# Seven products instead of eight in more slots of the up projection, and another order of the work on VectorE

**Profiler page.** One profiled execution on the slowest core, in us unless ns is written; L12 is line 12 of the kernel. 1 busy time (PEld: TensorE's weight loads), 2 busy tenths in 40 slices (PEclk: granted clock), 3 DMA queues, 4 the chain that ended last, 5 costly groups with the idle time before them and its releaser, 6 DMA issues.

```text
span 2972.0 us, 58833 instructions
## 1 busy us (share of the span) xinstructions
PE 2805.1 (94%) x22823; PEld 2229.6 (75%) x22823; DVE 1486.1 (50%) x3081; ACT 1069.7 (36%) x3237; POOL 563.1 (19%) x703
## 2 busy tenths in 40 slices
PE   7999989999988899999999899999998999999998
PEld 4778758897765567898766778768896679857888
DVE  7554447632343317662642454317645874446761
ACT  2234334422432214431655444224422134324431
POOL 0013110063222200044100221110061003210044
PEclk9999999999999999999999997699999999999999
DMA  5420124344222313443433003434441430123442
GB/s 153 157 64 6 43 65 142 128 137 114 70 79 80 106 58 119 136 132 108 141 102 105 6 15 113 128 104 141 130 137 58 134 114 5 24 54 127 131 127 82
DMA packets 356657, 287.84 MB, mean 97 GB/s; under 512 B 74700, under 2 KB 352764, under 8 KB 355996
## 3 DMA queue, kind: packets, MB, share of 16 engines
q1 hardware_dynamic: 337456, 267.03, 29.3%
q10 hardware_dynamic: 14828, 14.93, 1.5%
q0 software_dynamic: 4096, 2.11, 0.4%
HBM read 263.29 MB, written 20.73 MB: 96 GB/s over the span
## 4 chain that ended last, share of the span: by engine, by line
PE 86%; DVE 6%; issue 2%; ACT 2%; SPq 1%; DMA 1%; POOL 1%; ACTq 0%; POOLq 0%; DVEq 0%
PE bank L358 84%; SPq L2929 1%; DMA arena<-cache_mla_latent 1%; PE bank L3103 1%; POOL arena L1627 1%; PE bank L3126 0%; DVE h L1966 0%; DVE post_scaled L471 0%; DVE x L474 0%; PE bank L1579 0%; DVE small L1398 0%; DVE arena L1514 0%; DVE arena L1516 0%; DVE h L1965 0%; DVE h L453 0%
## 5 line engine op out<-in xcount | busy, mean ns | idle before, releaser
L358 PE MATMUL bank<-h,weights 128*128 128x320 f32 (+2 forms) x3152 | 796.0, 411 | 17.8 <-ACT h L440 17.8
L358 PEld LDWEIGHTS bank<-h,weights 128*128 128x128 f32 (+1 forms) x3152 | 572.1, 190 | 230.1 <-issue 32.1
L358 PE MATMUL bank<-arena,weights 128*128 128x320 f32 (+5 forms) x3088 | 672.5, 378 | 14.8 <-DVE arena L1516 6.8
L358 PE MATMUL bank<-arena 128*128 128x160 f32 (+7 forms) x5074 | 663.2, 294 | 9.7 <-DVE arena L2728 5.1
L358 PEld LDWEIGHTS bank<-arena,weights 128*128 128x128 f32 (+2 forms) x3088 | 508.7, 189 | 161.8 <-issue 27.5
L358 PEld LDWEIGHTS bank<-arena 128*128 128x128 f32 (+2 forms) x5074 | 566.3, 176 | 35.9 <-issue 10.8
L1627 POOL TENSOR_TENSOR arena<-arena,consts 128x256 f32<-128x256 f32 x162 | 118.8, 738 | 765.9 <-DVE arena L1954 450.2
L551 POOL TENSOR_TENSOR arena<-weights 128x512 f32<-128x512 f32 (+1 forms) x48 | 59.1, 1231 | 727.3 <-DMA weights<-ffn_w_down 632.0
L358 PE MATMUL bank<-h,arena 64*64 64x64 f32 (+3 forms) x2944 | 165.4, 229 | 12.2 <-POOL arena L1627 10.4
L358 PEld LDWEIGHTS bank<-h,arena 64*64 64x64 f32 (+1 forms) x2944 | 143.0, 141 | 18.0 <-POOL arena L1627 14.1
L874 DVE SCALAR_TENSOR_TENSOR arena<-arena,params 128x336 f32<-128x336 f32 x176 | 108.0, 614 | 65.8 <-ACT arena L734 56.9
(11 more groups left out here) (366 smaller groups left out, 3756.5 us busy)
## 6 DMA issues: line engine op xcount, KB each, us to landing
weights<-ffn_w_up SPq DMA_DIRECT2D x88, 1024.0 KB, 5.1
weights<-ffn_w_down SPq DMA_DIRECT2D x32, 1024.0 KB, 5.4
weights<-rw_wrkv SPq DMA_DIRECT2D x24, 1024.0 KB, 5.3
weights<-gdn_w_in SPq DMA_DIRECT2D x24, 1024.0 KB, 5.4
arena<-cache_mla_latent SPq DMA_DIRECT2D x128, 128.0 KB, 2.3
weights<-ffn_w_down SPq DMA_DIRECT2D x16, 768.0 KB, 5.0
weights<-rw_wo SPq DMA_DIRECT2D x8, 1024.0 KB, 5.3
weights<-gdn_wo SPq DMA_DIRECT2D x8, 1024.0 KB, 5.7
```

The source lines that it names most:

```text
L358: return pe.matmul(out, lhsT, rhs, start=first, stop=last, skip_group_check=True)
```

**Old kernel.**

| | before |
|---|---|
| median of three runs | 2973.45 us (2968.43 to 2973.81) |
| the profiled execution's own time, and its span | 2973.65 us, 2972.0 us |
| mean granted TensorE clock | 0.970 |
| TensorE matmul busy, share of the span | 2805.1 us, 94% |
| VectorE busy | 1486.1 us, 50% |
| ScalarE busy | 1069.7 us, 36% |
| 450 to 630 us (nearly all of the first layer's up stage): matmul, VectorE, ScalarE busy of 180.00 us | 179.99, 130.11, 83.52 us |
| one gate on VectorE (L855, L859, L861), mean ns of each | 562, 467, 267 |

**Task.**

```python
def causal_conv(x, buf, w):
    K = w.shape[0]
    T = x.shape[1]
    xp = jnp.concatenate([buf.astype(x.dtype), x], axis=1)
    y = xp[:, 0:T] * w[0]
    for j in range(1, K):
        y = y + xp[:, j:j + T] * w[j]
    return y, xp[:, T:]

def conv_ffn(x, buf, p, l):
    u, buf_new = causal_conv(x @ p['ffn_w_up'][l], buf, p['ffn_conv_w'][l])
    u = u + p['ffn_conv_b'][l]
    return (jax.nn.silu(u[..., :D_FF]) * u[..., D_FF:]) @ p['ffn_w_down'][l], buf_new
```

**Patch.** The fast slots of a layer were 4, 6, 8, ..., 20 (nine). They are now all slots from 4 to 21 but 7, 11, 15 and 19 (fourteen). Buffers and waits that counted two slots back now count one or two fast slots back. In VectorE's loop the difference U2 goes ahead of both convolutions, and c12 and c21 go ahead of the next slot's weight sums and the gates, which go last but for the mixes.

```diff
-        FASTS = range(4, 21, 2)
+        FASTS = [s for s in range(4, 22) if s % 4 != 3]
+        fast_index = {s: i for i, s in enumerate(FASTS)}
+
+        def fast_behind(l, s, n):
+
+            i = fast_index[s] - n
+            return slot_key(l, FASTS[i]) if i >= 0 else None
+
...
-                    if s - 4 in FASTS:
-                        act.wait_ge(*at("u2", slot_key(l, s - 4)))
-                    act.activation(S1C[s // 2 % 2], of(("fa", key))[:, 0:HN], ACT.Copy).then_inc(*to("s1c", key))
+                    if fast_behind(l, s, 2):
+                        act.wait_ge(*at("u2", fast_behind(l, s, 2)))
+                    act.activation(S1C[fast_index[s] % 2], of(("fa", key))[:, 0:HN], ACT.Copy).then_inc(*to("s1c", key))
...
-                conv(2 * s - 2)
                 if key:
                     fb, fc, fd = (of((name, key)) for name in ("fb", "fc", "fd"))
-                    if s - 2 in FASTS:
-                        dve.wait_ge(*at("c21", slot_key(l, s - 2)))
+                    if fast_behind(l, s, 1):
+                        dve.wait_ge(*at("c21", fast_behind(l, s, 1)))
                     dve.wait_ge(*at("m6", key))
                     dve.wait_ge(*at("s1c", key))
-                    dve.tensor_tensor(U2, fb[:, 0:HN], S1C[s // 2 % 2], ALU.subtract).then_inc(*to("u2", key))
-                conv(2 * s - 1)
+                    dve.tensor_tensor(U2, fb[:, 0:HN], S1C[fast_index[s] % 2], ALU.subtract).then_inc(*to("u2", key))
+                conv(2 * s - 2)
                 if key:
                     dve.wait_ge(*at("m5", key))
                     dve.wait_ge(*at("u2", key))
-                    if s - 2 in FASTS:
-                        dve.wait_ge(*at("c12", slot_key(l, s - 2)))
                     dve.tensor_tensor(TT, fc[:, 0:HN], U2, ALU.add).then_inc(*to("tt", key))
                     dve.wait_ge(*at("m7", key))
                     dve.wait_ge(*at("tt", key))
                     last_half(2 * s + 1, "c22", key, fd, TT, ALU.add)
+                conv(2 * s - 1)
+                if key:
+                    dve.wait_ge(*at("m3", key))
+                    last_half(2 * s, "c12", key, fb[:, HN:NT], TT, ALU.subtract)
+                    dve.wait_ge(*at("m4", key))
+                    dve.tensor_tensor(XP[:, (2 * s + 1) % 4, 2:2 + HN], fd[:, 0:HN], U2, ALU.add).then_inc(*to("c21", key))
                 if s + 1 in FASTS:
                     half_sums(dve, slot_key(l, s + 1), DVE_SUM)
                 if s % 2 == 0:
                     gate(s - 2)
                     gate(s - 1)
-                if key:
-                    dve.wait_ge(*at("m3", key))
-                    last_half(2 * s, "c12", key, fb[:, HN:NT], TT, ALU.subtract)
-                    dve.wait_ge(*at("m4", key))
-                    dve.tensor_tensor(XP[:, (2 * s + 1) % 4, 2:2 + HN], fd[:, 0:HN], U2, ALU.add).then_inc(*to("c21", key))
```

**Forecast.** TensorE was taken to set the up stages' time, with a new VectorE chain stalling it between neighbouring fast slots. 2973.5 - 20.5 (matmul) + 29 (stalls) + 30 (mixes, middle slots) = about 3012 us, taken as 3010, range 2984 to 3030.

**Effect.** The edit cost 1.9% of the run time.

The changed kernel takes 3026.97 us (median of four runs, 3023.95 to 3034.61). Beside runs of the kernel before on the same chip the ratio is 1.0191, with a 95% interval of 1.0171 to 1.0210: it is 1.9% slower. The profiled execution took 3026.41 us, its span is 3024.5 us, and the granted clock is 0.966 (0.970 before).

The account below looks back on a forecast made before the run.

Parts of the forecast that it names:

- Five more fast slots a layer save 20.5 us of matmul time: Up stages, TensorE: five more seven-product slots in each of four layers take away 20 x 1.02 = 20.5 us.
- A wait of about 0.8 us between neighbouring fast slots: m4 to c21, two weight sums, then m6: about 1.9 us against 1.09 us of m1; 36 stalls, 29 us.
- Gates and mixes delay U2 and c22 by about 2 us behind the even slots with mixes: Behind three even slots with mixes a layer, m3 and m4 wait about 2 us more, 24 us in all.
- The 6 us put down on top for middle slots: In the middle slot of three neighbouring fast slots, late differences add some 6 us.
- the price of the last neighbour: Slot 21 behind slot 20: no price of its own, counted among the 36 stalls of about 0.8 us and the mix waits.
- The sum: Whole kernel: 2973.5 - 20.5 + 29 + 30 = about 3012 us, taken as 3010 us.
- The strongest way to the other side: VectorE's queue runs ahead, sums and differences come in time, the whole gain stays: 2953 us; faster by over 0.2%: 0.10.

**Why the prediction was right in its direction and short in its size.**

The kernel became 53 us slower; 37 us slower (3010 us) had been forecast. The main cause is the place of the next slot's weight sums on VectorE: behind c21, which waits for the last product of the running slot, while the next slot's second product needs them. Putting the sums alone ahead of c12 and c21 again took 34.7 us out of slots 4 to 20 of the four layers (575.4 to 540.7 us). The second cause is that slot 21, the last one, became fast: with slot 21 alone made plain, the end of the stages (from the start of slot 21 to the tail transposes behind the first down slot, four layers together) took 118.1 us as before, not 142.1 us.

- **Five more fast slots a layer save 20.5 us of matmul time: right.** With sums, mixes and GpSimd moved, slots 4 to 20 took 531.6 us against 546.2 us before, 14.6 of the 16.3 us that the four extra fast slots there are worth.
- **A wait of about 0.8 us between neighbouring fast slots: right in kind, a little small.** It was 0.98 us: m6 started 1.99 us after m1 where 1.09 us is free, and the next products came 0.08 us late. At 32 of the 36 places that makes 31 us. The chain was as forecast from the rows: a hop of 0.20 us, c21, a sum, a second sum.
- **Gates and mixes delay U2 and c22 by about 2 us behind the even slots with mixes: right, 1.7 us** at slots 9 and 17, 13.6 us in four layers. The 6 us put down on top for middle slots did not come: at slots 5 and 13 TensorE waited for the sums only.
- **The step that failed is the price of the last neighbour, slot 21 behind slot 20.** The sum priced it like slots 9 and 17, a wait of 0.8 us for the weight sums and 2 us behind the mixes, 11 us in four layers, with no GpSimd in the chain. Measured, the end of the stages lost 28 us: it grew by 24.0 us although slot 21 itself should have saved 4.1 us. VectorE's four sums for slot 21 took 1.64 to 1.76 us each beside GpSimd's, in place of 0.68 or 0.69. So m6 waited 2.7 us in every layer, and as the gates, the mixes and U2 stand behind these sums, m3 started 10.8 to 10.9 us after the start of the slot, where five products alone need 5.43 us. That is 5.4 us of the 6.2 to 7.8 us that a layer lost there, against 2.8 us in the sum. Between the forecast's sum, 3012 us, and the 3027 us measured lie 15 us: this step makes 17 of them, and the other terms were put 2 us too high.
- **What was missed there was in the kernel and in the trace of before.** GpSimd makes the same kind of sums for the down projection, in three buffers that it shares in turn with VectorE's. One more fast slot at the end makes its groups wait for a later slot: in the kernel before the second group started at 600.50, when its weights had landed, and in the changed kernel it is released by the end of slot 20, as VectorE's c21 and sums are. What the two do to each other could be read before the change. In the timeline of the kernel before, VectorE's sums for slot 20 ran beside GpSimd's:

```profile
591.64 1.79 POOL L551 TENSOR_TENSOR arena<-weights 128x512 f32<-128x512 f32 x1 [152.76 <-DMA weights<-ffn_w_down]
```

```profile
592.34 1.64 DVE L553 TENSOR_TENSOR arena<-arena,weights 128x512 f32<-128x512 f32 x1
593.90 1.75 DVE L554 TENSOR_TENSOR arena<-weights 128x512 f32<-128x512 f32 x1
```

They took 1.64 and 1.75 us in place of 0.69, and TensorE did not wait for them, as slot 19 was plain and left VectorE the time: the sum for m6 was made at 593.98, and m6 started at 595.91. The forecast took the 0.68 and 0.69 us of an earlier slot for all of them. The Trainium skill, page "SBUF — State Buffer", section "Who interferes with whom", says that a VectorE instruction with two SBUF inputs contends with a GpSimd instruction that reads SBUF. The trace agrees: operations with two inputs there went from 0.69 to 1.64 us and from 0.42 to 1.38 us beside GpSimd, while U2, which reads one of its two inputs from a bank, kept its 0.33 us beside it (timeline of the changed kernel, first layer):

```profile
603.87 1.72 POOL L563 TENSOR_TENSOR arena<-arena,weights 128x512 f32<-128x512 f32 x1
...
604.65 0.33 DVE L903 TENSOR_TENSOR small<-bank,small 128x160 f32<-128x160 f32 x1 [0.19 <-PE bank L358]
```

- **The strongest way to the other side, TensorE never waiting (2953 us), did not come: TensorE waited for the sums 36 times, 34.8 us in all.** Another order and a plain slot 21 come near it. With the sums ahead of c12 and c21, the mixes of slots 8 and 16 in plain slots, and slot 21 plain, the kernel took 2953.90 us beside 2975.65 us of before, a ratio of 0.9932 (0.9910 to 0.9953). That it is so close to 2953 us is chance: this kernel has thirteen fast slots a layer, not fourteen, its stages saved 11.8 us, and the rest lies in sections that the change does not touch. But rows of three fast slots are not too much for VectorE: slots 4 to 20 took 534.5 us against 546.2 us before.

What stays open is how much of the 28 us at the end would remain if VectorE and GpSimd never ran side by side there. Holding GpSimd's second group of sums back until VectorE's sums of slot 21 were made, or until c22, only moved the wait, to U2 (4.03 us) or to a mix in the first down slot (2.42 us). No kernel kept the two apart throughout. Making slot 21 plain took work off VectorE and also let GpSimd start its second and third groups when their weights had landed, and no kernel did the one without the other: a fast slot 21 with more buffers for the sums was not run. So the side-by-side running is shown as what lengthens the operations, and a fast slot 21 as what makes that matter; which of its two effects weighs more is not shown.

**What to carry to other kernels.**

When an engine prepares the next step's operands, look at what stands ahead of the preparation in its queue: work that waits for the end of the running step puts its whole hand-over (here 0.20 + 0.23 + 0.72 + 0.69 us and a hop back) on the path of the engine that is meant to be kept busy. Price the last round of a loop by itself, with what other engines begin there, and take durations from rows of that place. Slack in a plain step hides long operations; before such a step is made shorter, read what it hides, and look at which buffers it takes from others that use them in turn.

**What the runs showed of the hardware that was not expected.**

- Beside GpSimd's sums the length of a VectorE operation with both inputs in the arena or the weights hardly depends on its size: 128 x 512 went from 0.69 to 1.64 us, 128 x 256 from 0.42 to 1.38 us, and 128 x 64 from 0.22 to 1.29 us. Small operations there lose the most for their size.
- After the same wait of 2.7 us the clock did not fall at the same place in every layer. In the first and third layers of the changed kernel the granted clock over the three products behind it averaged 0.71 and 0.67, and they took 4.73 and 5.01 us instead of 3.26. In the second and fourth layers it stayed at 1.00 there, and fell to 0.58 and 0.61 behind the next wait, of 2.32 us. With the old order and the new slots, a wait of 5.01 us was followed by a stretch at 0.50, the lower level (1.2 GHz). The waits of 0.75 us, eight of them in each layer ahead of slot 21, left the clock at 1.00.
- The lower clock cost time here only where TensorE set the pace. In the first and third layers the slow products ended before U2 was made, and m3 started as late as in the other two, where they had run at full clock.
